# Two transformer blocks on one core: expert outputs added in rounded pairs, three second rounds in place of eight, tail work reordered

### What does this kernel compute?

```python
# first block: x is 256 x 1024
h = rmsnorm(x, g_mix); proj = h @ w_in            # attention, LRU and memory branches, gates
x = x + merged @ w_out
h2 = rmsnorm(x, g_ffn)
# PEER: 8 heads, product keys, top 16 of 16384 experts per head and token
idx, gate = top-k of the sums of two score lists
act = gelu(einsum('chkd,cd->chk', u_tab[idx], h2))
x = x + einsum('chk,chkd->cd', gate * act, v_tab[idx])
x = rmsnorm(x, g_final)

# second block, two layers, D_FF = 2816
def forgetting_attention(q, k, v, log_f):         # layer 1
    cum = cumsum(log_f); s = q k^T * scale + cum_q - cum_k; p = softmax(causal(s)); return p v
for i in range(2):
    kvm = mem @ w_mem_kv[i]                       # memory keys and values
    x = layer_norm(ALPHA * x + concat(self_out, cross_out) @ w_out[i])
    if i == 0:
        ffn = (silu(x @ w_a) * (x @ w_b)) @ w_ffn_out
    else:                                         # 8 experts, top 2 per token
        top_vals, top_idx = top_k(x @ w_router + b_router, 2)
        gates = softmax(top_vals)
        ffn = sum over the chosen e of gates * ((silu(x @ w_in[e][:, :FF]) * (x @ w_in[e][:, FF:])) @ w_out[e])
    x = layer_norm(ALPHA * x + ffn)
```

### What was edited?

The four products that add an expert's output to the tokens become eight: the output is scaled by its gate and split into a rounded part and a remainder (`ye_hi`, `ye_low`), and the turned selection stays 0/1; the gate of each slot comes from two one-column products beside the turning. Second rounds are offered to the three experts with the largest counts instead of to all eight. The last expert gathers no tokens for a next one. The first six loads of expert 0 are issued as each slot's last user ends, and its first three pieces are split before the layer norm of layer 1's projection. The router's masks are made as each tile's scores come, and the counts are a product of their own. The forget gates are computed at the head of layer 1, the memory values of layer 1 at the end of the dense layer, whose down products wait for their rows alone and end by halves. Norms write and signal by halves. In the PEER front, ScalarE's work for the first step moves between the last query products, and the input weights no longer use the slot of the LRU weights.

```diff
+            pr(("forget",), "vector")
             memory_keys(layer)
-            memory_values(layer)
...
-            for t in range(TILES):
-                for h in range(HALVES):
+            for h in range(HALVES):
+                for t in range(TILES):
                     pr(("down", t, h), "vector")
+            memory_values(1)
...
+            pr(("count",), "scalar")
...
+            front_slot = itertools.cycle(s for s in range(FRONT) if s != pl.unit["lru_w"][0])
...
-            memory_unit(1, ("vm2", 1, TILES - 1))
+            pl.at += (4 - pl.at) % RING
+            memory_unit(1, ("km2", 1, 1))
...
+    E_OUT = [("y", h) for h in range(HALVES)]
+    OPENING = FIRST[:2] + E_OUT[:1] + FIRST[2:3] + E_OUT[1:]
+    LATE = FIRST[3:]
+    LAST = OPENING + GATHERED + LATE
     E_SPLITS = [j for j in E_SEQ if j[0] != "up"]
-    E_SPLITS = {False: E_SPLITS + FIRST + GATHERED, True: GATHERED + FIRST + E_SPLITS}
+    E_SPLITS = {False: E_SPLITS + LAST, True: GATHERED + FIRST + E_SPLITS + E_OUT}
+    OVER = 3
+    assert (OVER + 1) * (P + 1) > 2 * S
...
-        with eng.Fori(0, NE) as e:
-            n = eng.value_load(count_i[0:1, bass.ds(e, 1)], min_val=0, max_val=S)
+        eng.wait_ge(routed, 2)
+        with eng.Fori(0, OVER) as i:
+            n = eng.value_load(over_n[0:1, bass.ds(i, 1)], min_val=0, max_val=S)
             with eng.If(n > P):
-                body(e, e + NE, True)
+                body(eng.value_load(over_e[0:1, bass.ds(i, 1)], min_val=0, max_val=NE - 1), i + NE, True)
             with eng.Else():
-                skip(e + NE)
+                skip(i + NE)
...
+        for j in range(RING):
+            sp.wait_ge(product_ready, pl.nth[[u[3] for u in pl.units if u[1] == j][-1]])
+            expert_load(0, j)
         each_expert(sp, expert_loads, skip)
...
+        best_exps(0)
+        best_exps(1)
+        queries(12, 15)
+        gelu(0)
+        queries(15, 16)
+        scores(3)
+        diagonals(0)
...
+                if layer == 1 and c == 1:
+                    act.wait_ge(forget_exp, 1)
+                    own(act.activation(f_tmp[0:SH, :], f_tmp[0:SH, :], ACT.Exp))
+                    act.activation(f_tmp[0:SH, :], f_tmp[0:SH, :], ACT.Ln, bias=1.0).then_inc(forget_e, 1)
...
+            if layer == 1:
+                act.wait_ge(product_ready, pl.nth["V", pl.att2[1] + SH + MH2 - 1])
+                act.sem_inc(e_hi, N_SPLIT - len(LAST))
+                for j in OPENING:
+                    if j[0] == "y":
+                        pass_split(act, e_hi, j, -1)
+                    else:
+                        u, n = j[1] // 2, j[1]
+                        act.wait_ge(weight_in[u], pl.loaded[u] + e_loaded[u])
+                        act.activation(hi_of(n), piece(n), ACT.Copy).then_inc(e_hi, 1)
             root()
...
+            if kind == "y":
+                act.wait_ge(e_freed["scalar"], (b + 1 + over) * e_n["scalar"])
+                act.activation(ye_hi[:, 512 * n:512 * n + 512], wait_e(what, b, over), ACT.Copy, scale=slot_gate).then_inc(e_hi, 1)
+                return
...
-            bank = wait_e(("pickT", 0), b, over)[:, 0:TILES * P]
-            act.activation(pickT[:, :, :], bank.rearrange("p (t s) -> p t s", t=TILES), ACT.Copy).then_inc(e_freed["scalar"], 1)
+            bank = wait_e(("pickT", 0), b, over)
+            act.activation(slot_gate, bank[:, TILES * P:TILES * P + 1], ACT.Copy)
+            act.activation(pickT, bank[:, 0:TILES * P].rearrange("p (t s) -> p t s", t=TILES), ACT.Copy).then_inc(e_freed["scalar"], 1)
...
+                wait_freed(pe, ("x3T", KD - 1))
+                bank = begin(("forget",))
+                wf = col("w_forget", 0, KD * SH).rearrange("p (k n) -> p k n", k=KD)
+                for k in range(KD):
+                    ins = pe.matmul(bank[0:SH, 0:S], wf[:, k, :], actT[:, k, :], start=(k == 0), stop=(k == KD - 1))
+                end(ins, ("forget",))
...
-                pe.wait_ge(ff_low_ready, FC)
-                for t in range(TILES):
-                    for h in range(HALVES):
+                for h in range(HALVES):
...
+                    pe.wait_ge(ff_low_ready, sum(OUT_ROWS[:o + 1]))
...
-                pe.wait_ge(dense_low_ready, N_DENSE)
-                for t in range(TILES):
-                    for h in range(HALVES):
+                pe.wait_ge(ff_low_ready, FC)
+                for h in range(HALVES):
+                    pe.wait_ge(dense_low_ready, FC + HALVES * last + h + 1)
+                    for t in range(TILES):
                         for k in range(OUT_ROWS[last]):
                             down(last, h, k, t)
+                memory_values(1)
                 transposes("x3T", x_tok, 6)
         pe.sem_inc(e_product, e_at(GATHERED[0], False))
...
-                ins = pe.transpose(bank[:, t * P:(t + 1) * P], pickg[:, t, :], ident)
+                pe.transpose(bank[:, t * P:(t + 1) * P], pick[:, t, :], ident)
+            for t in range(TILES):
+                ins = pe.matmul(bank[:, TILES * P:TILES * P + 1], pick[:, t, :], r_den[:, t:t + 1], start=(t == 0), stop=(t == TILES - 1))
...
+            last = isinstance(b, int)
+            if last:
+                pe.wait_ge(e_product, b * N_EP + N_EP + e_at(GATHERED[0], False))
+                pe.sem_inc(e_product, HALVES)
+            elif not over:
                 gather_tokens(b, over)
             for j in SUMS:
                 t, h = divmod(j[1], HALVES)
                 bank = bank_of(j, b, over)
-                pe.wait_ge(e_freed["scalar"], b * e_n["scalar"] + e_n["scalar"] + e_nth(("y", h), over))
-                pe.matmul(bank, pickT[:, t, :], ye[:, 512 * h:512 * h + 512], start=True, stop=True).then_inc(e_product, 1)
-            if not over:
+                wait_split(pe, e_low, ("y", h), b, over)
+                pe.matmul(bank, pickT[:, t, :], ye_hi[:, 512 * h:512 * h + 512], start=True, stop=False)
+                pe.matmul(bank, pickT[:, t, :], ye_low[:, 512 * h:512 * h + 512], start=False, stop=True).then_inc(e_product, 1)
+            if last:
+                pe.wait_ge(e_product, b * N_EP + N_EP + e_at(("pickT", 0), False))
+                pe.sem_inc(e_product, 1)
+            elif not over:
                 turn_selection(b, over)
 
         def skip(b):
@@ -1523,6 +1580,7 @@
             pe.sem_inc(e_product, N_EP)
...
-            tell(dve.scalar_tensor_tensor(dst[:, t, :], src[:, t, :], rstd[:, t:t + 1], row, ALU.mult, ALU.mult), normed, n_normed, True)
+            for h in range(HALVES):
+                one = slice(512 * h, 512 * h + 512)
+                tell(dve.scalar_tensor_tensor(dst[:, t, one], src[:, t, one], rstd[:, t:t + 1], row[:, one], ALU.mult, ALU.mult),
+                     normed, n_normed, h == 1)
...
+                    half_residual(t, 0, ("down", t, 0))
+                for t in range(TILES):
+                    half_residual(t, 1, ("down", t, 1))
...
+            own(dve.tensor_copy(r_idxf[:, t, :], r_idx[:, t, :]))
+            own(dve.tensor_scalar(r_first[:, t, :], C("iota")[:, 0:NE], r_idxf[:, t, 0:1], None, ALU.is_equal))
+            own(dve.tensor_scalar(r_hot[:, t, :], C("iota")[:, 0:NE], r_idxf[:, t, 1:2], None, ALU.is_equal))
+            own(dve.tensor_tensor(r_mask[:, t, :], r_first[:, t, :], r_hot[:, t, :], ALU.add))
+        dve.sem_inc(masked, 1)
...
+            if kind == "y":
+                dve.scalar_tensor_tensor(ye_low[:, 512 * n:512 * n + 512], psum[:, E_BANK[what], :], slot_gate,
+                                         ye_hi[:, 512 * n:512 * n + 512].bitcast(F32), ALU.mult, ALU.subtract).then_inc(e_low, 1)
+                wait_split(dve, e_low, what, b, over)
+                dve.sem_inc(e_freed["vector"], 1)
                 return
```

More of the change, by code:

```diff
@@ L472, in two_blocks @@
     N_HI = HIS * UNIT // 2
-    top[0] = N_HI + 2 * FC * P
+    top[0] = N_HI + 2 * FC * P + TILES * P + 2 * D
     pick = area(TILES * P, P)
-    pickg = area(TILES * P, P)
-    pickT = area(TILES * P, P)
+    slot_gate = area(1)
     silu_e, gated = area(2 * S, S), area(2 * S, S)
-    ye = area(D)
-    logits, r_mask, r_hot = (area(TILES * NE, NE) for _ in range(3))
+    logits, r_mask, r_first, r_hot = (area(TILES * NE, NE) for _ in range(4))
     r_gate, r_slot = (area(TILES * (NE + 1), NE + 1) for _ in range(2))
@@ L545, in two_blocks @@
     ge_hi, ge_low = (again(name, FC * P, R32)[:, :].rearrange("p (f s) -> p f s", f=FC) for name in ("gated_hi", "gated_low"))
-    again("region_rest", REGION - N_HI - 2 * FC * P, F32)
+    pickT = again("pick_turned", TILES * P, R32)[:, :].rearrange("p (t s) -> p t s", t=TILES)
+    ye_hi, ye_low = (again(name, D, R32) for name in ("out_hi", "out_low"))
+    again("region_rest", REGION - N_HI - 2 * FC * P - TILES * P - 2 * D, F32)
     psum = ctx.enter_context(nc.psum_tensor("psum", [P, BANKS, 512], F32))
@@ L576, in two_blocks @@
     ff_hi_ready, ff_low_ready = sem("ff_hi_ready"), sem("ff_low_ready")
```

(136 more changed lines are left out.)

59 lines of the change are left out of this document (23 added, 36 removed).

### What does the profiler show before the change?

One profiled execution on the slowest core, in us unless ns is written; L12 is line 12 of the kernel. 1 busy time (PEld: TensorE's weight loads), 2 busy tenths in 40 slices (PEclk: granted clock), 3 DMA queues, 4 the chain that ended last, 5 costly groups with the idle time before them and its releaser, 6 DMA issues. The chain is left out here.

```text
span 2474.7 us, 27806 instructions
## 1 busy us (share of the span) xinstructions
PE 2202.0 (89%) x9550; PEld 1576.2 (64%) x9551; DVE 1540.9 (62%) x2503; ACT 1055.6 (43%) x1563; POOL 500.0 (20%) x530
## 2 busy tenths in 40 slices
PE   7989998777777777898999899879999999999995
PEld 6988867222222222366698786568778787787884
DVE  5755227666666665424454502379889898888885
ACT  3476013121212121206243214357667676776673
POOL 0000006777777777500000000000000000000000
PEclk9989999999999999999999999989999999999997
DMA  8444419999999999962354620199999999999991
GB/s 293 162 153 154 162 44 369 381 409 409 409 409 409 409 409 410 406 229 92 119 167 145 220 81 1 38 349 323 343 339 334 349 336 343 340 334 353 330 341 58
DMA packets 354624, 678.57 MB, mean 274 GB/s; under 512 B 13472, under 2 KB 221472, under 8 KB 354400
## 3 DMA queue, kind: packets, MB, share of 16 engines
q1 hardware_dynamic: 278720, 401.24, 48.3%
q0 software_dynamic: 75808, 276.07, 28.3%
HBM read 676.21 MB, written 1.05 MB: 274 GB/s over the span
## 5 line engine op out<-in xcount | busy, mean ns | idle before, releaser
L1329 PE MATMUL psum<-weight_ring,region 128*128 128x512 f32 x1024 | 498.1, 612 | 151.6 <-DMA weight_ring<-in_peer_v,region 136.4
L2009 DVE TENSOR_TENSOR weights_low<-weight_ring,piece_hi 128x2048 fp32r<-128x2048 f32 (+1 forms) x288 | 594.7, 2110 | 50.4 <-ACT piece_hi L1089 44.6
L1089 ACT ACTIVATE piece_hi<-weight_ring 128x2048 fp32r<-128x2048 f32 (+1 forms) x288 | 499.1, 1769 | 45.0 <-PE psum L1509 34.3
L1329 PEld LDWEIGHTS psum<-weight_ring,region 128*128 128x128 f32 x1024 | 175.7, 190 | 473.5 <-issue 435.8
L1859 DVE CUSTOM_DVE_ANT_0 weight_ring<-weight_ring,psum 128x1024 f32<-128x1024 f32 x224 | 273.4, 1221 | 214.7 <-DMA weight_ring<-in_peer_u,region 214.7
L1496 PE MATMUL psum<-piece_hi,tokens_hi 128*128 128x512 f32 x704 | 285.7, 406 | 7.9 <-DVEq L2058 5.1
L781 POOL DMA_INDIRECT weight_ring<-in_peer_u,region x256 | 247.5, 967 | 158.0 <-DVE region L1838 63.6
L1497 PE MATMUL psum<-weights_low,tokens_hi 128*128 128x512 f32 x704 | 278.7, 396 | 0.0
L1498 PE MATMUL psum<-piece_hi,tokens_low 128*128 128x512 f32 x704 | 278.6, 396 | 0.0
L789 POOL DMA_INDIRECT weight_ring<-in_peer_v,region x256 | 243.9, 953 | 89.0 <-issue 66.0
L1182 PE MATMUL psum<-actT,weight_ring 128*128 128x256 f32 x720 | 164.2, 389 | 4.3 <-ACT actT L822 4.3
(11 more groups left out here) (291 smaller groups left out, 3425.4 us busy)
## 6 DMA issues: line engine op xcount, KB each, us to landing
weight_ring<-in_w_exp_in SPq DMA_DIRECT2D x176, 1024.0 KB, 11.6
weight_ring<-in_w_exp_out SPq DMA_DIRECT2D x48, 1536.0 KB, 6.8
weight_ring<-in_w_in SPq DMA_DIRECT2D x12, 2048.0 KB, 7.9
weight_ring<-in_w_ffn_in SPq DMA_DIRECT2D x22, 1024.0 KB, 7.0
weight_ring<-in_w_exp_out SPq DMA_DIRECT2D x8, 2048.0 KB, 9.1
weight_ring<-in_w_out SPq DMA_DIRECT2D x6, 2048.0 KB, 8.4
weight_ring<-in_w_in_fox SPq DMA_DIRECT2D x5, 2048.0 KB, 7.8
weight_ring<-in_w_ffn_out SPq DMA_DIRECT2D x6, 1536.0 KB, 6.4
```

What stands on the lines that cost most here:

```text
L1089: act.activation(dst, src, ACT.Copy).then_inc(e_hi, 1)
L1329: ins = pe.matmul(psum[:, peer_bank(t, half), :], diag[:, k, :], v_row(n)[:, 512 * half:512 * half + 512], start=(s < TILES and k == 0), s ...
L2009: dve.tensor_tensor(low_of(n), piece(n), hi_of(n).bitcast(F32), ALU.subtract).then_inc(e_low, 1)
```

### How fast was the old version?

| | before |
|---|---|
| time, median of 3 | 2476.06 us |
| the profiled execution's own time | 2476.5 us |
| its span | 2474.7 us |
| mean granted clock of TensorE | 0.974 |
| PE, DVE, ACT, POOL busy | 89%, 62%, 43%, 20% |
| HBM traffic | 677 MB, 274 GB/s over the span |

### What happened to the run time?

| | before | after |
|---|---|---|
| median of 8 runs | 2476.04 us | 2417.65 us |
| lowest to highest | 2475.62 to 2477.36 | 2416.68 to 2420.23 |
| the profiled execution's own time | 2476.5 us | 2415.7 us |
| its span | 2474.7 us | 2413.9 us |
| mean granted clock | 0.974 | 0.985 |

A forecast was written before the change was run, and what follows sets the result against it. TensorE was taken to bound the experts. Terms 10 + 10 + 4 + 8 + 8 + 9 + 2 + 2 = 53 us, so 2476 - 53 = 2423 us; expected 2424 us, 2408 to 2444 us eight times in ten.

The forecast's parts named there:

- the new order of the PEER front: In the PEER front: reordering ScalarE's work gives about 2 us, or nothing, since the gathers set that stage.
- The rival by which ScalarE's first GELU would hold back the gathers: PEER stage: late query products start the gathers some 60 us later, about 2485 us; any slower result had chance 0.02.
- Rounded pairs in place of f32 products: Products adding expert outputs: 1.5 us saved per expert, some lost to shorter cover for splits, 10 us over eight.
- the gather it leaves out: Last expert: no longer gathering tokens for a round that never comes saves 4 us, an estimate.
- The rival of full DMA queues: Expert stage: if about 340 GB/s is DMA's ceiling, the experts' 10 us gain falls away, 2433 us; no chance given.
- Skipped second rounds: Between the last sum and the closing norm: three skipped rounds in place of eight save about 10 us.
- The forget gates: PE's 5.7 us wait for them goes, with some matmuls after it at the lower clock: 8 us.
- The dense tail: Waits of 4.4 us and 4.0 us (last gated rows), and the norm gap filled by memory values, give 9 us.
- The norms by halves: Norms handled by halves give 2 us.
- The entry of the experts: Before the first expert: splitting three pieces ahead and earlier masks take most of PE's waits there, 8 us.

### Why was the prediction right, and where its sum was not?

The forecast was a gain of 53 us, from PE waits that end and from work taken off PE and off the serial tail of a kernel that PE paces. Measured were 58.4 us (2476.04 to 2417.65 us). The direction and most of the mechanism held, but one term was missed almost whole and others were too large. That the sum came so near is in part luck: the front and the PEER stage gave 16.9 us more than forecast, the other terms together some 9 us less. With the front's one missed line taken back the kernel gains 46 us, not 58.

**The main cause.** The gain is a sum of waits of PE and of serial work taken away: 18.9 us in the front and the PEER stage, 12.0 in the dense tail, 10.8 in the experts, 8.1 behind them, 6.6 at their entry, 4.2 around the projections and the attention. The largest stretch is the front's 14.9 us, and most of it is the slot of the LRU weights. Before, the input weights whose turn fell on that slot could be loaded only after the second group of LRU products, and ScalarE stood 17.4 us until they had landed, PE 10 us. Then PE ran 5 us at a granted clock of 0.50, the 1.2 GHz level. With that slot put back alone the kernel took 2429.87 us, 12.2 us more. The prediction gave the new order of the PEER front 2 us and the slot nothing, and the two stretches gave 18.9. The step that failed was that term: it looked at the order of ScalarE's work alone. The wait stood in the waits of PE as 10.1 us for ScalarE; following ScalarE's own wait one step back would have named the load.

**PEER.** The forecast 2 us for the new order of ScalarE's work, or nothing. From the first gather to the end of the last value product takes 693.0 us instead of 697.0; in the seven kernels that have the new order it took 693.0 to 696.0. So against the one profile before the gain is somewhere between 1 and 4 us, and it was not tried alone. The rival by which ScalarE's first GELU would hold back the gathers by some 60 us did not come about.

**The experts.** Rounded pairs in place of f32 products were to save 1.5 us per expert, of which 10 us in all would stay. The products did save 1.5 us (3.44 to 1.94 us), but the products that fetch the gates and the turning grew by 0.6 us, which the sum had no term for: the interval fell from 101.7 to 100.8 us. With f32 products in the new kernel it was 102.2 us, and the time 2429.99 us. For the last expert, 4 us were forecast for the gather it leaves out. From the end of its last output product to the end of its sums it took 7.7 us before, 4.6 after and 5.3 in the new kernel with f32 products, so the missing gather is worth 2.5 us of its 3.6 on PE: it had covered the splits of the output, for which PE now stands 0.3 and 0.7 us and the sums start late. The two terms were 14 us and gave 10.8, of which 1.3 us lie ahead of the first expert's sums (99.6 us instead of 100.9), where the opening stretch at the lower clock became shorter. An f32 product takes four passes, says the Trainium skill (FP8 and Floating Point Precision, TensorE Precision Notes); the trace agrees nearly, with 0.86 us for one of 512 columns and 0.24 us for a rounded one, 3.6 times as much.

**The rival of full DMA queues**, by which the transfers and not PE pace the experts, fell. The DMA share was full before and after, yet between the new kernel with f32 products and the one with rounded pairs the rate went from 338 to 344 GB/s, as PE became 1.4 us faster per expert. From 1690 to 2290 us ScalarE never waited for a load.

**Skipped second rounds.** Forecast 10 us for five of them, measured 8.1 us (16.1 to 8.0 us of idle time). With eight rounds back alone it was 18.6 us, and the kernel took 2429.57 us: one round costs 2.1 us, so five are worth 10.5 us, and 2.4 us went to the new form.

**The forget gates.** Forecast 8 us, and right: with them put back behind the projections the stretches are 7.8 us longer and the time 2427.23 us, 9.6 us more. The 5.7 us wait is followed by 6 us at a granted clock of 0.55.

**The dense tail.** Forecast 9 us, for two waits of PE ahead of down products and for a gap at the norm filled with the memory values. Up to the last down product 12.0 us were gained, of which 8.5 are two waits with the lower clock behind the second, shown by putting them back alone (2424.99 us). Behind it some 4.5 us were given back: from the last down product to the attention the time fell by only 0.8 us, though the forget gates, put back alone, lengthen it by 5.3. By halves both tiles finish their sums together, and the memory values, moved into the gap, cover 7.1 us of it, while PE still waits 3.0 and 2.5 us for the norm. In the old order the second tile's products covered the first tile's norm, and PE waited 3.6 us for the second's, 4.3 us in all. PE's waits in this stretch, without the one for the forget gates, rose from 4.3 to 7.2 us, which is 2.9 of the 4.5; the rest stays open. So of this term the waits were right and the filled gap was not. That this order is the reason was read from the traces and not tried alone.

**The norms by halves.** Forecast 2 us, and not tried alone. The traces show little of it: PE's longest wait for a norm fell from 3.6 to 3.0 us, but in the whole kernel there are four such waits, 11.6 us, where there were three, 10.7 us, and the closing norm ends the kernel only 0.2 us sooner.

**The entry of the experts.** Forecast 8 us, measured 6.6 us, but only in part for the reasons given. The prediction put it down to splitting three pieces ahead and to the earlier masks. Moved back behind the routing, the early splits cost 1.6 us in time (2419.2 us, inside the spread of the executions) and 0.5 us in that stretch, for ScalarE and VectorE have little else to do while PE gathers. PE's wait for the first pieces fell by 3.3 us all the same (5.1 to 1.8 us); the likely reason is that the fourth piece's remainder no longer stands ahead of the tokens', which was not tried. The routing gave 2.9 us, from the last router product to the first of the counting and placing (4.7 to 1.8 us): in the trace the masks are ready per tile and the gates no longer stand ahead of them.

**The clock.** Long waits cost more than their length: in the kernels that have them, PE ran at about half the clock behind the wait of 10 us (0.50), of 5.7 us (0.55) and of 4.4 us (0.52). The Trainium skill (TensorE: Matmul & The Clock Gate, What's actually happening) puts it as a throttled default that activity releases, with the two levels of 1.2 and 2.4 GHz. The trace agrees in these rows. The 2.1 us wait ahead of the down products, in the kernel with the dense tail's two waits put back, left the granted clock at 1.00.

### What carries over to other kernels?

When PE's wait names another engine, look at what that engine waited for before pricing the change: here PE's 10 us for ScalarE were a load held up by one long-lived buffer in a short rotation, worth 12 us. Price the small products that a new form needs beside the large ones that it saves. A gap filled with other work is a gain only as far as the old order did not already cover it, as the traces of the dense tail suggest.

### What did the runs show that was not expected?

- A full DMA share (1.02 to 1.03) was not a ceiling: 338 and 344 GB/s both showed it, and the pace followed PE.
- A skipped round of the expert loop costs 2.1 us, though the trace shows no engine at work but for one table load of 1.28 us on ScalarE in all the rounds together.
- The splits of three weight pieces (6.93 us of VectorE) were almost free behind a gather of 6.7 us: put back there, they lengthened that stretch by 0.5 us.
- The gather of the first expert's tokens took 6.6 us on PE after and 5.4 before: the granted clock was 0.62 from 1575 to 1588 us after and 0.74 from 1616 to 1630 us before, so 1.2 us of what the entry gained went to the clock.
